# One 6.3 MB load for each of experts 6 to 29 in place of three of 2.1 MB

## The diff under test

The host stacks gate, up and down so that each partition's rows of one expert lie together, 48 KB. Experts 0 to 5 of each layer come in two loads, gate with up and then down, and so do experts 30 and 31, with the first of the two by halves of columns. Experts 6 to 29 come in one load of three places, which waits for `down_done` of expert e-3. The arrival of gate and up, and of all three for experts 6 to 29, is counted on the semaphore of the first place. The ring's numbering is shifted by two, so that an expert's three places lie side by side.

```diff
             def expert_srcs(L, e):
-                g, u, d = a[f"l{L}_expert_w_gate"], a[f"l{L}_expert_w_up"], a[f"l{L}_expert_w_down"]
...
+                w = a[f"l{L}_gate_up_down"]
+                w = w[e] if type(e) is int else w[bass.ds(e, 1)].rearrange("o p n c -> p (o n) c")
+                return [w[:, 0:2], w[:, 2:3], w]
...
-                def expert_loads(e, r, parts=(0, 1, 2)):
+                def expert_loads(e, r, parts=(0, 1)):
...
-                        used = ("gu_done", "gu_done", "down_done")[k]
+                        used = ("gu_done", "down_done")[k]
                         sp.wait_ge(S[used], NE * L + e - 2)
-                        load(EXP_BASE[L] + 3 * r + k, src)
+                        load_at(EXP_BASE[L] + 3 * r + 2 * k, 2 - k, src)
...
-                def in_then_down(i0, i1):
+                def whole(e, r):
+
+                    sp.wait_ge(S["down_done"], NE * L + e - 2)
+                    s = slot_of(EXP_BASE[L] + 3 * r)
+                    sp.dma_start(ring[:, s:s + 3, :], expert_srcs(L, e)[2]).then_inc(full[s], 16)
+
+                def wholes(i0, i1):
 
                     with sp.Fori(i0, i1) as i:
                         for r in range(3):
-                            expert_loads(sp.snap(i * 3 + r), r, (0, 1))
-                            expert_loads(sp.snap(i * 3 + (r - 1)), (r - 1) % 3, (2,))
+                            whole(sp.snap(i * 3 + r), r)
                 expert_loads(3, 0)
                 expert_loads(4, 1)
-                expert_loads(5, 2, (0, 1))
-                in_then_down(2, HALF // 3)
+                expert_loads(5, 2)
+                wholes(2, HALF // 3)
...
-                in_then_down(HALF // 3, 10)
+                wholes(HALF // 3, 10)
                 in_by_halves(30, 0)
-                expert_loads(29, 2, (2,))
                 in_by_halves(31, 1)
-                expert_loads(30, 0, (2,))
-                expert_loads(31, 1, (2,))
+                expert_loads(30, 0, (1,))
+                expert_loads(31, 1, (1,))
...
                 def expert_in(e, r, i):
                     pe.wait_ge(S["xw_ready"], e + (NE - 1) * L)
-                    wg, wu = [arrive(EXP_BASE[L] + 3 * r + k, i, KT) for k in range(2)]
-                    gate_up(wg, wu, S["gu_done"])
+                    gate_up(*arrive_in(3 * r, i), S["gu_done"])
```

More of the change, by code:

```diff
@@ L170, in program @@
         S = {n: sem(n) for n in (
-            "half0_30 half1_30 half0_31 half1_31 hot_zeroed x0T_half0 x0T_half1 wbd_loaded unit0_part0 unit0_part1 unit0_part2 consts_loaded x_loaded params_loaded router_loaded rbias_loaded gb1_loaded gb2_loaded "
+            "half_30 half_31 hot_zeroed x0T_half0 x0T_half1 wbd_loaded unit0_part0 unit0_part1 unit0_part2 consts_loaded x_loaded params_loaded router_loaded rbias_loaded gb1_loaded gb2_loaded "
             "l1small_loaded pads_zeroed z0_done z0_act z0_dve xc_ready softplus_e softplus_done gate_ps gate_sig "
@@ L181, in program @@
         full = [sem(f"ring_full{i}") for i in range(RING)]
-        ovf = [{n: sem(f"ovf{L}_{n}") for n in "gate_in up_in down_in xw gu gu_evac turn silu h down y_evac sel eq out".split()} for L in range(2)]
+        ovf = [{n: sem(f"ovf{L}_{n}") for n in "gate_up_in down_in xw gu gu_evac turn silu h down y_evac sel eq out".split()} for L in range(2)]
         block = ctx.enter_context(nc.Block())
@@ L207, in pt_at @@
             return 2048 + 512 * (js[0] + u) if t == 0 else 512 * (2 * js[0] + u)
-        PT = [ring[:, (MIX_BASE[1] + 5 + i) % RING, :] for i in range(2)]
+        PT = [ring[:, (MIX_BASE[1] + 7 + i) % RING, :] for i in range(2)]
         TURN = [(0, 7), (2, 3), (0, 7), (2, 3)]
@@ L217, in slot_of @@
         def slot_of(n):
-            return n % RING
+            return (n + 2) % RING
         def arrived(n):
[L222 to L226, removed]
+            parts = 0
+            for m in range(n % RING, n + 1, RING):
+                if m in (MIX_BASE[1] + 7, MIX_BASE[1] + 8):
+                    parts += 4
+                elif any(EXP_BASE[L] <= m < EXP_BASE[L] + 3 * NE and
+                         ((m - EXP_BASE[L]) % 3 == 1 or ((m - EXP_BASE[L]) % 3 == 2 and 6 <= (m - EXP_BASE[L]) // 3 < 30)) for L in range(2)):
+                    pass
+                else:
+                    parts += 1
             return 16 * parts
@@ L260, in expert_srcs @@
             def expert_srcs(L, e):
-                g, u, d = a[f"l{L}_expert_w_gate"], a[f"l{L}_expert_w_up"], a[f"l{L}_expert_w_down"]
-                if type(e) is int:
-                    return [w[e].rearrange("(p k) c -> p k c", p=128) for w in (g, u, d)]
-                return [w[bass.ds(e, 1)].rearrange("o (p k) c -> p (o k) c", p=128) for w in (g, u, d)]
+                w = a[f"l{L}_gate_up_down"]
+                w = w[e] if type(e) is int else w[bass.ds(e, 1)].rearrange("o p n c -> p (o n) c")
+                return [w[:, 0:2], w[:, 2:3], w]
             for L in range(2):
@@ L292, in _ @@
                             for q in (2 * h, 2 * h + 1):
-                                part = ring[:, 0, 1024 * q:1024 * q + 1024].rearrange("p (k c) -> p k c", k=2)
-                                sp.dma_start(part, src[:, 2 * q:2 * q + 2]).then_inc(full[0] if q == 3 else S[f"unit0_part{q}"], 16)
+                                part = ring[:, 2, 1024 * q:1024 * q + 1024].rearrange("p (k c) -> p k c", k=2)
+                                sp.dma_start(part, src[:, 2 * q:2 * q + 2]).then_inc(full[2] if q == 3 else S[f"unit0_part{q}"], 16)
                         continue
@@ L302, in _, with load_at @@
                         sp.dma_start(cst[:, :], a["consts"]).then_inc(S["consts_loaded"], 16)
+                def load_at(n, slots, src):
+                    s = slot_of(n)
+                    sp.dma_start(ring[:, s:s + slots, :], src).then_inc(full[s], 16)
                 for e in range(3):
-                    for k, src in enumerate(expert_srcs(L, e)):
-                        n = EXP_BASE[L] + 3 * e + k
+                    for k, src in enumerate(expert_srcs(L, e)[0:2]):
+                        n = EXP_BASE[L] + 3 * e + 2 * k
                         m = n - RING - MIX_BASE[L]
-                        if m >= 0:
+                        if m >= 0 or (k == 0 and m == -1):
+                            m += 1 - k
                             if L == 0:
@@ L313, in _ @@
                                              (S["pv_done"], 4) if m < 7 else (S["resid_ps"], 8 + m - 4)))
-                        load(n, src)
-                def expert_loads(e, r, parts=(0, 1, 2)):
+                        load_at(n, 2 - k, src)
+                def expert_loads(e, r, parts=(0, 1)):
                     for k, src in enumerate(expert_srcs(L, e)):
-                        if k not in parts:
+                        if k == 2 or k not in parts:
                             continue
-                        used = ("gu_done", "gu_done", "down_done")[k]
+                        used = ("gu_done", "down_done")[k]
@@ L334, in in_then_down @@
-                def in_then_down(i0, i1):
+                    s, src = slot_of(EXP_BASE[L] + 3 * r), expert_srcs(L, e)[0]
+                    sp.dma_start(ring[:, s:s + 2, 0:2048], src[:, :, 0:2048]).then_inc(S[f"half_{e}"], 16)
+                    sp.dma_start(ring[:, s:s + 2, 2048:4096], src[:, :, 2048:4096]).then_inc(full[s], 16)
+                def whole(e, r):
+                    sp.wait_ge(S["down_done"], NE * L + e - 2)
+                    s = slot_of(EXP_BASE[L] + 3 * r)
+                    sp.dma_start(ring[:, s:s + 3, :], expert_srcs(L, e)[2]).then_inc(full[s], 16)
@@ L354, in again @@
                             sp.wait_ge(v["down"], e * (NWIN - 1))
-                        for k, src in enumerate(srcs):
-                            dst = ring[:, slot_of(EXP_BASE[L] + k), :].rearrange("p (k c) -> p k c", k=src.shape[1])
-                            sp.dma_start(dst, src).then_inc(v[("gate_in", "up_in", "down_in")[k]], 16)
+                        s = slot_of(EXP_BASE[L])
+                        sp.dma_start(ring[:, s:s + 2, :], srcs[0]).then_inc(v["gate_up_in"], 16)
+                        sp.dma_start(ring[:, s + 2:s + 3, :], srcs[1]).then_inc(v["down_in"], 16)
                     again(0)
@@ L493, in mixer0 @@
                     mm(bank[0][:, 0:128], hot, hot, start=True, stop=True)
-                w = ring[:, 0, :].rearrange("p (k c) -> p k c", k=KT)
+                w = ring[:, 2, :].rearrange("p (k c) -> p k c", k=KT)
                 for k in range(KT):
@@ L501, in mixer0 @@
                     if k == 6:
-                        pe.wait_ge(full[0], 16)
+                        pe.wait_ge(full[2], 16)
                     for m in range(4):
@@ L812, in arrive, with arrive_in @@
                     return ring[:, slot_of(n0), :].rearrange("p (k c) -> p k c", k=k)
+                def arrive_in(n, i):
```

(26 more changed lines are left out.)

## The computation

```python
for layer in range(DEPTH):
    x = _layernorm(DN_ALPHA * x + mixers[layer](x), *norms1[layer])
    x = _layernorm(DN_ALPHA * x + _hier_moe(x, *moes[layer]), *norms2[layer])
...
def expert_block(args):                 # inside _hier_moe; each token goes to 2 experts
    xb, eb = args
    h = jax.nn.silu(xb @ w_gate[eb]) * (xb @ w_up[eb])
    return h @ w_down[eb]
```

## Baseline

| what | before |
|---|---|
| time, median of 3 runs | 1247.55 us (1247.37 to 1248.99) |
| time of the profiled execution / its span | 1248.63 us / 1246.6 us |
| PE busy | 1188.0 us (95%) |
| mean DMA rate over the span | 363 GB/s, 452.54 MB |
| queue q1 (the ring's loads) | 440.55 MB, 86.0% of 16 engines |
| gate and up matmuls, L782 (L783 runs beside it) | 456.0 us busy in all, x1024 |
| down matmuls, L793 (L794 beside it) | 232.2 us busy in all, x512 |
| PE idle before L782, ended by the up load | 9.0 us |
| PE idle before L793, ended by the down load | 2.5 us |

### One profiled run, no edit

How to read it: one execution, slowest core, us unless ns; L and a number is a source line. 1 busy time by engine, 2 the same in 40 slices (tenths; PEclk the granted TensorE clock), 3 DMA queues, 4 the chain that set the end, 5 groups by cost and what they waited for, 6 DMA issues and landing times.

```text
span 1246.6 us, 14766 instructions
## 1 busy us (share of the span) xinstructions
PE 1188.0 (95%) x5612; PEld 524.2 (42%) x5612; DVE 275.9 (22%) x816; ACT 207.0 (17%) x482; POOL 83.6 (7%) x125
## 2 busy tenths in 40 slices
PE   9999999999997999999999899999999999999895
PEld 7876533333332333334446557533333333333331
DVE  3424311111111111113234736211111111111113
ACT  1401111011101111011124732210111011011111
POOL 0000100000000000000100430100000000000000
PEclk9999999999998999999999899999999999999998
DMA  9984599999999999999993036799999999999994
GB/s 353 408 328 169 217 422 411 429 428 427 427 428 427 428 428 427 428 423 405 327 301 138 1 117 227 286 396 428 429 429 428 428 428 427 427 428 428 428 422 182
DMA packets 52525, 452.54 MB, mean 363 GB/s; under 512 B 4368, under 2 KB 8528, under 8 KB 26880
## 3 DMA queue, kind: packets, MB, share of 16 engines
q1 hardware_dynamic: 49056, 440.55, 86.0%
q0 software_dynamic: 2704, 9.23, 2.2%
q10 hardware_dynamic: 720, 2.12, 0.4%
HBM read 448.74 MB, written 3.15 MB: 362 GB/s over the span
## 4 chain that ended last, share of the span: by engine, by line
PE 76%; DMA 13%; ACT 4%; DVE 3%; issue 2%; SPq 1%; POOL 0%; DVEq 0%; POOLq 0%; ACTq 0%
PE bank L782 29%; PE bank L793 14%; PE bank L802 8%; DMA ring<-in_l_expert_w_up 6%; PE bank L541 6%; DMA ring<-in_l_expert_w_down 5%; PE bank L486 4%; PE bank L513 4%; ACT work L1134 2%; PE bank L504 1%; PE bank L870 1%; SPq L332 1%; DMA work<-x_rows,ints 1%; PE bank L669 1%; PE bank L652 1%
## 5 line engine op out<-in xcount | busy, mean ns | idle before, releaser
L782 PE MATMUL bank<-ring,work 128*64 128x512 f32 x1024 | 456.0, 598 | 16.6 <-DMA ring<-in_l_expert_w_up 9.0
L783 PE MATMUL bank<-ring,work 128*64 128x512 f32 x1024 | 456.2, 598 | 0.0
L782 PEld LDWEIGHTS bank<-ring,work 128*64 128x64 f32 x1024 | 135.6, 137 | 321.3 <-issue 315.0
L793 PE MATMUL bank<-ring,work 128*64 128x512 f32 x512 | 232.2, 596 | 6.8 <-DVE work L1595 4.4
L794 PE MATMUL bank<-ring,work 128*64 128x512 f32 x512 | 232.3, 597 | 0.0
L1595 DVE TENSOR_TENSOR work<-work,bank 128x256 f32<-128x256 f32 x64 | 27.0, 421 | 619.7 <-ACT work L1126 619.7
L802 PE MATMUL bank<-work 64*128 64x512 f32 x512 | 127.2, 615 | 9.9 <-DVE work L1623 2.1
L783 PEld LDWEIGHTS bank<-ring,work 128*64 128x64 f32 x1024 | 135.5, 137 | 0.0
L793 PEld LDWEIGHTS bank<-ring,work 128*64 128x64 f32 x512 | 69.8, 138 | 152.0 <-issue 146.8
L1130 ACT ACTIVATE work<-bank 128x512 f32<-128x512 f32 x62 | 37.0, 597 | 582.0 <-PE bank L783 582.0
L435 POOL COPY work<-work 128x512 f32 x62 | 38.1, 615 | 797.5 <-PE bank L783 753.1
(11 more groups left out here) (240 smaller groups left out, 747.5 us busy)
## 6 DMA issues: line engine op xcount, KB each, us to landing
ring<-in_l_expert_w_down SPq DMA_DIRECT2D x64, 2048.0 KB, 27.5
ring<-in_l_expert_w_gate SPq DMA_DIRECT2D x60, 2048.0 KB, 20.6
ring<-in_l_expert_w_up SPq DMA_DIRECT2D x60, 2048.0 KB, 24.6
ring<-in_l_w_in SPq DMA_DIRECT2D x9, 2048.0 KB, 20.8
ring<-in_l_expert_w_gate SPq DMA_DIRECT2D x8, 1024.0 KB, 30.6
ring<-in_l_expert_w_up SPq DMA_DIRECT2D x8, 1024.0 KB, 31.7
ring<-in_l_w_out SPq DMA_DIRECT2D x2, 2048.0 KB, 20.9
ring<-in_l_w_out SPq DMA_DIRECT2D x8, 512.0 KB, 15.8
```

The source lines that it names most:

```text
L782: mm(bank[4][0:64, :], window[:, k, :], wg[:, k, :], start=(k == 0), stop=(k == KT - 1))
L783: last = mm(bank[4][64:128, :], window[:, k, :], wu[:, k, :], start=(k == 0), stop=(k == KT - 1))
L793: mm(bank[6][0:64, :], hin[:, k, :], wd[:, k, 0:512], start=(k == 0), stop=(k == 3))
```

## A guess before measuring

The prediction took DMA to bound the experts of both layers; 1247.5 us plus a later stream start of 2 x 11.5 us gave 1270.5 us, put slightly higher at 1272 us, with a range of 1262 to 1287.

## Timing with the edit

New time over old: 1.055, so slower.

| what | before | after |
|---|---|---|
| time, median | 1247.46 us (4 runs, 1245.55 to 1248.99) | 1317.12 us (4 runs, 1311.33 to 1323.94) |
| ratio, 95% interval | | 1.055 (1.0522 to 1.0577) |
| time of the profiled execution / its span | 1248.63 / 1246.6 us | 1311.33 / 1309.3 us |
| mean granted TensorE clock | 0.990 | 0.975 |
| queue q1 (the ring's loads) | 440.55 MB | 440.54 MB |

A forecast was written before the change was run, and what follows sets the result against it.

The forecast's parts named there:

- DMA bounds the experts: Experts of both layers: the queue moves 427 GB/s at a DMA share of 1.01, so 6.29 MB cost 14.7 us.
- Each stream starts later: Expert 6 of each layer: its load waits for down(3), not in(3), 16.4 us later; down(5) fills 4.9, leaving 11.5 us.
- So each stream ends 11.5 us later, and what follows it shifts with it: End of each layer, on the last down load: it and all that follows shift by 11.5 us, twice in all.
- That covers a start-up of a few us: Loop over experts: about 4 us of the load before covers start-up; each us missing costs half per expert, up to 25.
- the likely case: Whole kernel: the time held likely, put slightly above the 1270.5 us of the sum, at 1272 us.
- The longer rows don't help: Expert loads: longer rows gain nothing, as 16 engines are already full and the SyncE work saved isn't on the path.
- the way to the other side: Both streams: 48 KB rows at 450 GB/s save 36 us, giving 1235 us; chance 0.07 for faster by over 0.2%.

## Afterwards

### Why the prediction was wrong

The prediction had the direction and one of three terms. It said 1272 us with a range up to 1287; the kernel took 1317.12, against 1247.46 before. In what follows a layer is the stretch from the first issue that waits for down(3) to the start of down(31): 376.0 and 376.1 us before, 410.8 and 403.6 after.

**DMA bounds the experts.** Right. Before, the ring's queue ran at 427 to 429 GB/s through both layers, and that was the resource that the change made idle. One reading beside it was off: the down load on which it let a layer end, at 573.0 and 1222.9, is that of expert 30, not the last one. So 163.6 MB moved in those 386 us, 424 GB/s with the first load's start in it, and not 165.7 MB at 429.

**Each stream starts later, 11.5 us in each layer, 23 us in all.** Right in mechanism and about right in size. With the places freed late but gate-up and down arriving apart, the kernel took 1273.87 us, 26 us over before. That run is close to the 1272 us forecast; the forecast describes it, not the change. A little of its cost is not the start: TensorE's work behind in(29) ends the layer there too (39.5 us, 1214.9 to 1254.4), some 2 us later than the loads would have.

**"So each stream ends 11.5 us later, and what follows it shifts with it."** This failed. It let the layer end on a down load, as before. But in(29) now waits for the whole of expert 29, and TensorE has 39.5 us of work behind that landing (1252.6 to 1292.1). The down load of expert 30 landed at 595.8 and 1278.3, and with the 6.5 us of TensorE that followed it before, down(31) would have started 9.7 and 7.3 us sooner than it did. The end moved from DMA to TensorE. With no queue loss at all, issue to in(29) would take 18.2 us for the first load (888.5 to 906.7, on an empty queue) and 23 times 14.6, the pace per expert of the kernels whose queue was full. With the 39.5 us that is 393.5 us, against 376 before: 17.5 us in each layer, not 11.5. Arrival as a whole had no price of its own in the sum; as the only edit it made the kernel take 1270.39 us, 22 us over before.

**"That covers a start-up of a few us."** This failed, and it is the larger part. The prediction saw the loop, put at most 25 us on its failing, and then took 1.5 us of that into the likely case. The layers took 410.8 and 403.6 us against the 393.5 just worked out, so 17 and 10 us were lost to a queue that ran dry. The loop is: an expert lands, TensorE needs 10.7 us to free the next expert's places, and the load issued then lands 19.4 us later, 30.1 us for two experts. On paper 10.7 + 18.2 us, 14.5 for each, just fits under the 14.6 of a full queue. In the trace the DMA engines were without a packet of the ring for about 8.0 of the 329 us from 221 to 550 and 6.4 of the 325 us from 908 to 1233 (means of the 16), where with half of in(e) left out it was 1.0 and 1.7. Nothing was left for what comes on top, and the traces show three such things. The first of an engine's packets after it ran dry takes about 2.4 us, where a 48 KB packet in a full queue takes 1.8. TensorE's granted clock was half (1.2 GHz) in more places, 69 us in all against 27, and 38 against 7 within the two layers' experts. And a pause that had been free now counts. It is this one, in the first layer, at the branch in the middle of the experts:

```profile
403.55 1.11 PE L792 MATMUL bank<-ring,work 128*64 128x512 f32 x1 [6.61 <-issue]
```

Around it two loads were issued 21.3 us apart instead of 14.6:

```profile
394.45 0.33 SPq L344 DMA_DIRECT2D ring<-in_l_gate_up_down  x1
...
415.77 0.33 SPq L344 DMA_DIRECT2D ring<-in_l_gate_up_down  x1
```

The kernel before has the same pause, 6.4 us long, and lost nothing that its end shows, since DMA was full throughout: 427 GB/s from 350 to 450 us.

**"The longer rows don't help."** Right. With the same waits but three loads of 16 KB rows the kernel took 1318.84 us, no different from the changed one. The Trainium skill, "DMA: Bandwidth & Descriptors", Specifications, puts the ceiling of the path into SBUF at 435 GB/s; the trace agrees, with 433 GB/s in its best slice. By that the way to the other side that the prediction named, 450 GB/s, wasn't open.

**The main cause.** Freeing the places as a whole and waiting for them as a whole takes the look-ahead out of the ring. Alone, the late freeing costs 26 us and the late start of in(e) 22 us. Together they cost 70 us, as then each load is issued only when TensorE has finished a turn that itself began with the landing of a load, 3.8 us (median) before the load in hand lands. With half of in(e) left out it was 5.6 us. That the turn of TensorE closes this loop is shown: leaving out four of eight steps of in(e) in experts 6 to 29 took the changed kernel from 1317.12 to 1280.97 us, at a lower clock, and its loads from 15.3 and 15.05 us apart to 14.63 in both layers. The same cut in the kernel that frees late but counts the parts apart moved 1273.87 to 1272.29 us. Restoring both waits and keeping layout, numbering and the joined gate-up load gave 1245.25 us, 0.9984 of before (0.9964 to 1.0003).

How the 27 us of the dry queue divide over slow first packets, clock and pauses was not tried. Each of the three is seen in the traces, and none was taken away by itself. The 27 us themselves are an estimate, since the 393.5 us are worked out and not measured. Nor is it settled in full why arrival as a whole alone cost 22 us and not the 31 us that I expected of it: the end, put at 10.1 us a layer, came to 8.3 and 7.0, and the rest is open.

### What to carry to other kernels

Merging loads merges two waits as well: the wait for space (now the last reader of the whole frees it) and the wait for data (now the last byte starts the first reader). Price both, and then write down the loop from landing through compute and freeing to the next landing; divide it by the loads in flight and compare it with the transfer time of one. If the two are within a few per cent, every pause of compute that the queue used to hide will show in the time. And look again at what ends a stage: with coarser loads it may be the compute behind the last landing rather than the last transfer.

### What the runs showed of the hardware

- Rows of 48 KB move slightly faster than rows of 16 KB in a full queue: a packet of 48 KB took 1.815 us, one of 16 KB 0.614 us (medians), which is 27.1 and 26.7 GB/s for each of 16 engines.
- A load of 6.3 MB on an empty queue took 18.2 us from issue to the matmul that waited for it. The Trainium skill, "DMA: Bandwidth & Descriptors", Anatomy of one DMA, gives 2.0 us plus the bytes at 436 GB/s for a load issued from GpSimd; an estimate by that is 16.4 us, so this one from SyncE took 1.8 us more.
- A high DMA share doesn't prove a full queue. The changed kernel's share of 0.98 hides the slow first packets of each restart, which count as busy; its 414 and 419 GB/s show them.
